# Spreading the factors of a norm: a repeated factor column against a diagonal under a matrix of ones

## What was changed

The multiplication into the identity is taken out of `diag` and `cdiag`, so VectorE does the reciprocal alone and signals TensorE with it. TensorE takes a column of 128 factors, repeated 128 times by a stride of zero, as weights, and the identity as the moving operand, four times for four blocks of 128 tokens, where it had one matmul of 512 columns with ones as weights. In the count that places the background steps, the two stages are put down at 0.2 us in place of 0.8 us.

```diff
-VECTOR_US = {"prep": 1.28, "high": 0, "unit": 0.45, "cdiag": 0.8, "diag": 0.8, "cols": 0.15, ...
+VECTOR_US = {"prep": 1.28, "high": 0, "unit": 0.45, "cdiag": 0.2, "diag": 0.2, "cols": 0.15, ...
...
                 elif name == "diag":
                     dve.wait_ge(s["q_sd"], count("q_sd", "cols", a_))
-                    done(V_.reciprocal(small[:, 24:28], small[:, 16:20]))
-                    TTo(blocks(sums(a_)), again(ident[:], 4), first(small[:, 24:28], P), ALU.mult).then_inc(s["q_diag"], 1)
+                    V_.reciprocal(small[:, 24:28], small[:, 16:20]).then_inc(s["q_diag"], 1)
...
                 elif name == "cdiag":
                     dve.wait_ge(s["q_sd"], count("q_sd", "cvar", *stage[1:]))
-                    done(V_.reciprocal(small[:, 112:116], small[:, 104:108]))
-                    TTo(blocks(cs[:]), again(ident[:], 4), first(small[:, 112:116], P), ALU.mult).then_inc(s["q_diag"], 1)
+                    V_.reciprocal(small[:, 112:116], small[:, 104:108]).then_inc(s["q_diag"], 1)
...
+            def along_tokens(factors, stage, signal):
+
+                free(stage)
+                for t in range(4):
+                    last = mm(PS[:, bank_of[stage][0], t * P:(t + 1) * P], factors[:, t:t + 1].broadcast_to([P, P]), ident[:],
+                              start=True, stop=True)
+                last.then_inc(s[signal], 1)
...
                 elif name == "spread":
                     pe.wait_ge(s["q_diag"], count("q_diag", "diag", a_))
-                    over_partitions(sums(a_), stage, "q_spread")
+                    along_tokens(small[:, 24:28], stage, "q_spread")
...
                 elif name == "cnorm":
                     pe.wait_ge(s["q_diag"], count("q_diag", "cdiag", *stage[1:]))
-                    over_partitions(cs[:], stage, "q_spread")
+                    along_tokens(small[:, 112:116], stage, "q_spread")
```

More of the change, by code:

```diff
@@ L80 @@
          "gbias": "gate_set"}
-VECTOR_US = {"prep": 1.28, "high": 0, "unit": 0.45, "cdiag": 0.8, "diag": 0.8, "cols": 0.15, "cvar": 0.15, "mean": 0.15, "var": 0.15,
+VECTOR_US = {"prep": 1.28, "high": 0, "unit": 0.45, "cdiag": 0.2, "diag": 0.2, "cols": 0.15, "cvar": 0.15, "mean": 0.15, "var": 0.15,
              "inv": 0.15, "fcols": 0.15, "finv": 0.15, "fturn": 1.25, "spread": 0, "sq": 0, "turn": 0, "dev": 0, "sig": 0,
```

## What the kernel has to compute

```python
def rmsnorm(x, w):                                   # four kinds of place, both blocks
    y = x * lax.rsqrt(jnp.mean(x * x, axis=-1, keepdims=True) + EPS)
    return y * w
def layer_norm(x, g, b):                             # conformer_conv: over groups of 128 channels
    mu = jnp.mean(x, axis=-1, keepdims=True)
    var = jnp.mean(jnp.square(x - mu), axis=-1, keepdims=True)
    return (x - mu) * lax.rsqrt(var + EPS) * g + b
...
x = x + mix1(rmsnorm(x, norm1_w) @ w_in) @ w_out     # delta rule and dilated attention
u = causal_dwconv(rmsnorm(x, norm2_w) @ w_up, ffn_conv_w)
x = x + (silu(gate) * up) @ w_down
x = rmsnorm(x, final_norm_w)
x = x + [spatial_gating(...), conformer_conv(...)] @ w_out_2   # 31 taps, then layer_norm by group
x = x + square(relu(rmsnorm(x, norm2_g) @ w_ff1)) @ w_ff2
x = rmsnorm(x, final_g)
```

## Baseline

| | before |
|---|---|
| median of three runs | 2598.08 us |
| the profiled execution, time / span | 2599.83 us / 2598.2 us |
| mean granted TensorE clock | 0.985 |
| busy: TensorE, VectorE, ScalarE | 2498.2 us (96%), 1492.2 us (57%), 1105.3 us (43%) |
| VectorE busy, 1330 to 1560 us and 1850 to 2075 us | 175.95 of 230 us, 184.27 of 225 us |
| TensorE's matmuls waited for a residual add (L1570) | 10.8 us in 6 waits |
| TensorE's matmuls waited for the low half of an activation (L1590) | 7.7 us in 2 waits |
| TensorE's matmuls waited for a sum of squares (L1596) | 9.5 us in 3 waits |

### Its profile

How to read it: one execution, slowest core, us unless ns; L and a number is a source line. 1 busy time by engine, 2 the same in 40 slices (tenths; PEclk the granted TensorE clock), 3 DMA queues, 4 the chain that set the end, 5 groups by cost and what they waited for, 6 DMA issues and landing times.

```text
span 2598.2 us, 35525 instructions
## 1 busy us (share of the span) xinstructions
PE 2498.2 (96%) x13930; PEld 2040.9 (79%) x13930; DVE 1492.2 (57%) x2457; ACT 1105.3 (43%) x1779; POOL 67.2 (3%) x118
## 2 busy tenths in 40 slices
PE   6999997999899999999999999889999999999997
PEld 4878875778788788887788888777888788888886
DVE  4114325666446666656658954465788756655555
ACT  3123334676735344445544553444343434433332
POOL 1000000000000000000000000000000000000000
PEclk9999998999999999999999999989999999999999
DMA  5322213111054555565534554423332232333331
GB/s 191 98 81 81 81 65 102 59 59 35 13 182 154 162 193 191 195 205 176 167 98 153 188 184 135 143 65 104 90 92 89 89 98 89 114 109 97 96 97 64
DMA packets 318466, 304.29 MB, mean 117 GB/s; under 512 B 10223, under 2 KB 277860, under 8 KB 318180
## 3 DMA queue, kind: packets, MB, share of 16 engines
q1 hardware_dynamic: 303332, 243.92, 31.2%
q0 software_dynamic: 14976, 58.20, 5.5%
HBM read 244.41 MB, written 57.67 MB: 116 GB/s over the span
## 4 chain that ended last, share of the span: by engine, by line
PE 85%; DVE 7%; ACT 3%; issue 3%; DMA 2%; SPq 0%; POOLq 0%; POOL 0%; DVEq 0%; ACTq 0%
PE PS L2021 13%; PE PS L2023 13%; PE PS L2022 13%; PE PS L1727 12%; PE PS L2038 7%; PE PS L2039 7%; PE PS L2040 7%; PE PS L1852 3%; PE PS L1838 1%; PE PS L1980 1%; PE PS L1956 1%; PE PS L1968 1%; DVE wl L1284 1%; DVE cg L1674 1%; ACT wh L941 1%
## 5 line engine op out<-in xcount | busy, mean ns | idle before, releaser
L2021 PE MATMUL PS<-hh,wh 128*128 128x512 f32 x1728 | 683.8, 396 | 2.3 <-DVE hl L1543 1.6
L2023 PE MATMUL PS<-hh,wl 128*128 128x512 f32 x1728 | 673.8, 390 | 0.0
L2022 PE MATMUL PS<-hl,wh 128*128 128x512 f32 x1728 | 673.6, 390 | 0.0
L941 ACT ACTIVATE wh<-raw 128x1024 fp32r<-128x1024 f32 x352 | 366.8, 1055 | 514.2 <-PE PS L2040 381.5
L1284 DVE TENSOR_TENSOR wl<-raw,wh 128x1024 fp32r<-128x1024 f32 x286 | 347.7, 1228 | 390.7 <-ACT wh L941 390.5
L1570 DVE TENSOR_TENSOR x<-x,PS 128x512 f32<-128x512 f32 x432 | 294.1, 686 | 183.2 <-PE PS L2040 182.4
L2021 PEld LDWEIGHTS PS<-hh,wh 128*128 128x128 f32 x1728 | 325.2, 188 | 74.4 <-issue 4.8
L2022 PEld LDWEIGHTS PS<-hl,wh 128*128 128x128 f32 x1728 | 325.3, 188 | 70.9 <-issue 4.6
L2023 PEld LDWEIGHTS PS<-hh,wl 128*128 128x128 f32 x1728 | 325.0, 188 | 68.2
L2038 PE MATMUL PS<-fh,wh 128*128 128x512 f32 x864 | 344.6, 399 | 18.6 <-DVE x L1570 10.8
L2039 PE MATMUL PS<-fl,wh 128*128 128x512 f32 x864 | 340.0, 394 | 0.0
(11 more groups left out here) (293 smaller groups left out, 2531.3 us busy)
## 6 DMA issues: line engine op xcount, KB each, us to landing
raw<-in_w_ff SPq DMA_DIRECT2D x128, 512.0 KB, 3.9
raw<-in_w_up SPq DMA_DIRECT2D x88, 512.0 KB, 4.4
wl_s<-wl POOLq DMA_DIRECT2D x66, 512.0 KB, 5.4
wl<-wl_s SPq DMA_DIRECT2D x66, 512.0 KB, 3.5
raw<-in_w_in SPq DMA_DIRECT2D x60, 512.0 KB, 3.9
raw<-in_w_down SPq DMA_DIRECT2D x44, 512.0 KB, 5.0
raw<-in_w_out SPq DMA_DIRECT2D x32, 512.0 KB, 4.1
qkvz_s<-st POOLq DMA_DIRECT2D x16, 512.0 KB, 2.9
```

Of the source, the lines that this page charges most:

```text
L941: A(whs(slot), raw[:, k % 2], ACT.Copy).then_inc(s["w_hi"], 1)
L2021: mm(bank, wh[:, k % 4, cut], hh[:, kk, span(a_)], start=kk == 0, stop=False)
L2022: mm(bank, wh[:, k % 4, cut], hl[:, kk, span(a_)], start=False, stop=False)
L2023: last = mm(bank, wl[:, k % 4, cut], hh[:, kk, span(a_)], start=False, stop=kk == KT - 1)
```

## Forecast, written ahead of the run

The prediction took TensorE, busy 96% of the span, to set the end. Direct gain 2.8 us less 1.1 us for new matmuls left 1.7, plus 1 us from order and backlogs: 2598.1 - 2.7, about 2595.4 us, range 2588 to 2603 (8 in 10).

## On the chip

The edit hardly moved the run time (+0.15%).

The changed kernel takes 2602.68 us (median of 20 runs, 2598.9 to 2608.95) against 2597.88 us for the kernel before (20 runs, 2595.59 to 2601.67). The ratio is 1.0015 with a 95% interval of 1.0009 to 1.0022: 4.8 us slower, small but clear of zero. The profiled execution has a span of 2601.1 us at a mean clock of 0.986.

A forecast was written before the change was run, and what follows sets the result against it.

The forecast's parts named there:

- The shorter budget moves taps and norm steps a little earlier: Background steps placed earlier and freed VectorE shorten backlogs behind residual adds and low halves: 1 us gained.
- about 2.8 us is what the end can gain directly: Row norms: TensorE's matmuls waited in four places, 3.2 us together; each wait shrinks by at most its 0.7 us multiplication.
- That adds 0.07 us sixteen times, 1.1 us: TensorE: four float32 matmuls of 128 columns at 0.93 us replace one of 512 at 0.86 us, a cost.
- The strongest way to end slower is the new order: Background step one matrix product earlier delays residual add or low half: two or three waits, about 2605 us; slower by over 0.2%, 0.16.
- the likeliest of the three chances: Whole kernel's time within 0.2% of before: 0.57, against faster by over 0.2%, 0.27, and slower by over 0.2%, 0.16.
- the two gains: About 2.8 us from TensorE's shorter row norm waits, and 1 us from earlier steps and shorter VectorE backlogs.
- the loss that was named as the rival: New order makes residual adds or low halves late, about 2605 us; chance of slower by over 0.2%, 0.16.

## Afterwards

### Why the prediction was right and wrong

The main cause of the outcome is the count (the table of costs by which the order of all stages is built), not the new way to spread. With the new spread and the old count the kernel took 2598.12 us (ratio to before 0.9998, 0.9989 to 1.0007); with the old spread and the new count it took 2606.71 us (1.0032). The loss sits in the convolution's norms: with the count of 0.8 us given back to these alone, 2598.3 us (1.0001).

*"The shorter budget moves taps and norm steps a little earlier ... I put 1 us on that", as a gain.* This is the step that failed. I took the count for a slope: 0.6 us shorter, so placed 0.6 us earlier. It is a threshold. Beside a group of a down projection there is room for 0.70 us; 0.8 us never fits, 0.2 us always does, so seven of the eight steps went up to seven groups ahead, and in six of these cases their use came just one group, 1.36 us, behind them. There VectorE has not yet done the feed-forward's convolution and the residual adds that stand ahead in its order, and TensorE waits: 0.97 us for the reciprocal in two places (1455 and 1528 us), 0.9 us for a late residual add in two others. Without the change it had none of these four. The two stretches with these norms grew by 3.2 us each, 6.4 us together; the four waits are 3.7 us of it, and the rest is not taken apart. With each use put off to the end of its run of groups, the first stretch lost 0.4 us in place of 3.2; the second still lost 3.15, part of it the clock's, and the kernel took 2600.96 us (1.0008, 0.9999 to 1.0017).

*"A wait can shrink by no more than the multiplication that caused it, so ... about 2.8 us is what the end can gain directly."* The bound held and the estimate did not. It was also put too high for the trace it came from: one of the four waits was 1.5 us, which can give 0.7, and the other three were 0.56 to 0.57 us each, so 2.4 us at the most. The waits for the diagonal of the row norms did shrink, by 0.57 us around 1214 us for one, and TensorE then waited longer at the next thing that VectorE owed it: 1.67 us in place of 1.01 for a residual add at 1223 us, 2.39 in place of 1.71 at 1262 us. VectorE had come free earlier and idled for ScalarE, 1.62 us in place of 0.89. Shown by the new spread with the old count: the run of work that lost a wait was 0.65 to 0.71 us ahead in three places, and the next run gave 0.65 to 0.75 us back. The stage whose end matters there was ScalarE's output, on which the multiplication had no hold. The Trainium skill, page Perfetto Trace Analysis, section Optimization Strategy, says to find the gaps on the engine that is optimized, what semaphore each waits for, and how that dependency could start or end sooner. In this case's traces the dependency did end sooner and the gap of 0.57 us closed, and the next gap grew by 0.66 us.

*"That adds 0.07 us sixteen times, 1.1 us" for the new matmuls.* Right in kind and small: 0.89 us against 0.86 in a running stream, 0.99 to 1.00 against 0.97 behind a wait, so 0.03 us each and 0.5 us in all. A repeated column loads as weights like any other: 190 ns at the median, against 188 ns for the old form.

*"The strongest way to end slower is the new order ... two or three waits ... for about 2605 us."* This is what came, with more and shorter waits than I named, for the reciprocal as much as for residual adds, and at a lower price. The time of 2602.68 us lies just inside the upper end of the range, by the sum gone wrong: -2.8, +1.1 and -1 us were put down; the operands alone came to -0.7 us by the medians (interval -2.9 to 1.8 us), and the order, with these operands, to the rest, some 5.5 us. That the time stayed within 0.2% of before, as the likeliest of the three chances had it, was luck: neither of the two gains shows, and the loss that was named as the rival did.

What stays open is TensorE's clock. In the changed kernel the granted clock from 1245 to 1275 us was 0.94, a mix of its two levels of 1.2 and 2.4 GHz, and the work from 1196 to 1455 us took 261.07 us where it had taken 259.46. With the old count given back to the convolution alone the clock there was 0.94 too. With the old count for both steps, or with the use of the reciprocals put off, it was 1.00, behind the same wait of 2.4 us in all four. The kernel before, and the old spread with the new count, had a wait of 1.7 us there and 1.00. Whether the longer wait makes the lower clock likelier, one profile each can't say. The two kernels with 0.94 there had a higher clock around 860 us, worth 1.0 us in the changed one, so a part of this cancels in the time.

### What to carry to other kernels

A number in a scheduler's cost table acts through the room that it is compared with: before it is changed, build the order with the old and the new value and see which steps move, how far, and how much work is left between a step and its use. A shorter step on an engine that runs late at that place is no reason to use its result sooner. And a wait that is taken away counts only when the next wait on the same engine isn't for something that ends at the same time as before.

### What the runs showed of the hardware that was not expected

Four float32 matmuls of 128 by 128, each with weights of its own read from one column by a stride of zero, cost 0.89 us, as good as one of 512 columns with 0.86 us. And with the same order and the same wait of 2.4 us at about 2020 us, the granted clock of the 40 us from 2010 us was 0.91 in one profile and 0.96 in another, and the stretch from 1900 to 2069 us was 1.5 us longer at the lower clock: more than any one new wait that the change brought (0.97 us).
